# Eight-core encoder block on Trainium2: squares summed on TensorE, root read from PSUM, one projection lagged, dt from raw fp32 weights

### What is the reference?

```python
mod = (c @ ada_w[l] + ada_b[l])[:, None, :]
shift_mix, scale_mix, gate_mix, shift_mlp, scale_mlp, gate_mlp = jnp.split(mod, 6, axis=-1)
h = rms_norm(x, norm_mix_g[l]) * (1.0 + scale_mix) + shift_mix   # x * rsqrt(mean(x*x) + eps) * g
(..., ssm_z, ssm_xbc, ssm_dt, gate_logits) = _split(h @ w_in[l], IN_SPLITS)
# ssm_xbc -> causal 4-tap convolution, silu;  ssm_dt (16 columns) -> softplus(. + dt_bias)
...
```

### What does the change do?

Six things change together. (1) TensorE takes each squared tile by itself, in eight matmuls with a column of ones that accumulate over the tiles in PSUM; VectorE's adds go. (2) `x_scaled` reads the spread inverse root directly in PSUM (`tr`), without ScalarE's copy to `maps`; the first `mix_rows` moves behind the spread. (3) The first tile is scaled before the second gain, and weight unit 0 and 1 are loaded after mix pieces 1 and 5 instead of before pieces 0 and 4. (4) In the loop over tiles conv1 runs two tiles behind conv0. (5) dt is one plain fp32 product of raw weights (16 columns, stored twice to fill 32) with the scaled x, in two parts of four column groups of TensorE, one ahead of the last conv0 tile, one after conv1; the shift's part is a small product of its own (`dt_shifts`), added as a bias when ScalarE copies dt out. (6) The split of the dt weights on VectorE goes, and the final summing matmul takes 128 rows instead of 32. (Semaphore names are left out of the diff.)

```diff
--- before.py
+++ after.py
@@ -185,7 +185,7 @@
         negmask = sb("negmask", [P, P])
         ones = sb("ones", [P, P])
         eps = sb("eps", [P, 1])
-        w_dt = sb("w_dt_parts", [P, KT, 2, HEADS], F32R)
+        dt_shift = sb("dt_shift", [P, 1])
         mod = sb("mod", [P, MODS])
         a_mix = sb("a_mix", [P, KT])
         a_mlp = sb("a_mlp", [P, KT])
@@ -204,7 +204,7 @@
         id_ = con[:, K_ID:K_ID + P]
         tri = con[:, K_TRI:K_TRI + P]
         low = con[:, K_LOW:K_LOW + P]
-        sum_parts = con[0:2 * HEADS, K_SUM:K_SUM + HEADS]
+        sum_parts = con[:, K_SUM:K_SUM + HEADS]
         group_rows = con[:, K_SEL:K_SEL + 1]
         c_sb = par[:, C_C:C_C + KT]
         valid = par[:, C_VALID:C_VALID + NB]
@@ -224,7 +224,9 @@
         st = ctx.enter_context(nc.psum_tensor("st", [P, T], F32))
         st0, ms = st[:, 0:HALF], st[:, HALF:T]
         mix_columns = ms[:, MODS:MODS + 2 * KT]
-        rstd = maps[:, 0, :]
+        rstd = tr[:]
+        w_dt = ybuf[:, HALF:HALF + 2 * KT * HEADS].rearrange("p (k h) -> p k h", k=KT)
+        dt_shift_sum = st[:, HALF - 1:HALF]
 
         mix_buffers = [swb[:], bias[:], raw[:, 2], raw[:, 3]] + [ring[:, n] for n in range(ADA_RING)]
@@ -324,9 +326,9 @@
                 sp.dma_start(area[:, k, :], x_in[k]).then_inc(x_in_s[k], 16)
             sp.dma_start(con[:], con_in).then_inc(S["con_in"], 16)
             sp.dma_start(ybuf[:, 0:4 * HD], lam_in).then_inc(S["lam_in"], 16)
-            sp.dma_start(ybuf[:, HALF:HALF + KT * HEADS], dt_in).then_inc(S["wdt_in"], 16)
+            sp.dma_start(ybuf[:, HALF:HALF + 2 * KT * HEADS], dt_in).then_inc(S["wdt_in"], 16)
             for q in range(MIX_PIECES):
-                if q in (0, 4):
+                if q in (2, 6):
                     sp.dma_start(raw_unit(q // 4), w_in[q // 4]).then_inc(raw_loaded(q // 4)[0], 16)
                 mix_piece(q)
             for n in (2, 3):
@@ -453,19 +455,20 @@
                 mm.then_inc(S["mix_cols"], 1)
 
             pe.wait_ge(S["ready"], 2)
-            pe.wait_ge(S["sq_used"], KT)
-            for c in range(NB):
-                mm = pe.matmul(ms[:, c:c + 1], maps[:, 2, c * P:(c + 1) * P], ones[:, 0:1], start=True, stop=True)
-            mm.then_inc(S["ms_ready"], 1)
-            pe.wait_ge(S["par_in"], 16)
-            mix_rows(0)
+            for k in range(KT):
+                pe.wait_ge(S["sq_ready"], k + 1)
+                for c in range(NB):
+                    mm = pe.matmul(ms[:, c:c + 1], maps[:, 1 + k % 2, c * P:(c + 1) * P], ones[:, 0:1],
+                                   start=k == 0 and c == 0, stop=k == KT - 1 and c == NB - 1)
+                mm.then_inc(S["sq_used"], 1)
 
             pe.wait_ge(S["root_inverted"], 1)
             pe.wait_ge(S["con_in"], 16)
             for c in range(NB):
                 mm = pe.matmul(tr[:, c * P:(c + 1) * P], rms[:, 2, c:c + 1].to_broadcast([P, P]), id_, start=True, stop=True)
-                if c % 4 == 3:
-                    mm.then_inc(S["root_spread"], 1)
+            mm.then_inc(S["root_spread"], 1)
+            pe.wait_ge(S["par_in"], 16)
+            mix_rows(0)
             mix_turn(0)
             mix_rows(1)
             mix_turn(1)
@@ -501,36 +504,47 @@
             def whole(i):
                 return 0, 0, T
 
-            def dt_window(ks):
-
-                if ks[0] == 0:
-
-                    pe.wait_ge(S["rstd_ready"], 2)
-                    pe.wait_ge(S["wdt_split"], 2)
-                for k in ks:
-                    for t, x in enumerate((h_hi, h_lo)):
-                        for a in (0, HALF):
-                            mm = pe.matmul(tr[0:2 * HEADS, a:a + HALF], w_dt[:, k].rearrange("p a h -> p (a h)"),
-                                           x[:, k, a:a + HALF], start=k == 0 and t == 0, stop=k == KT - 1 and t == 1)
-                if ks[-1] == KT - 1:
-                    mm.then_inc(S["dt_summed"], 1)
+            def dt_part(b):
+
+                pe.wait_ge(S["x_scaled"], KT)
+                pe.wait_ge(S["wdt_in"], 16)
+                for a in (0, HALF):
+                    for i in range(MIX_GROUPS):
+                        k, g = b * MIX_GROUPS + i, 32 * i
+                        mm = pe.matmul(tr[g:g + 32, a:a + HALF], w_dt[:, k, :], area[:, k, a:a + HALF],
+                                       start=b == 0, stop=b == 1, tile_position=(0, g))
+                mm.then_inc(S["dt_summed"], 1)
+
+            def dt_shifts():
+
+                pe.wait_ge(S["mix_rows"], KT)
+                pe.wait_ge(S["mix_taken"], KT)
+                for k in range(KT):
+                    g = 32 * (k % MIX_GROUPS)
+                    pe.matmul(dt_shift_sum[g:g + 32], w_dt[:, k, :], mod[:, k:k + 1],
+                              start=k < MIX_GROUPS, stop=k >= KT - MIX_GROUPS, tile_position=(0, g))
 
 
             first_half, second_half = range(0, KT // 2), range(KT // 2, KT)
             for k in range(KT):
                 if k + 2 < KT:
                     mix_rows(k + 2)
+                if k == KT - 1:
+                    dt_part(0)
                 columns_job("conv0", whole, window_ready, range(k, k + 1))
                 if k + 2 < KT:
                     mix_turn(k + 2)
-                columns_job("conv1", whole, None, range(k, k + 1))
-                dt_window(range(k, k + 1))
+                if k >= 2:
+                    columns_job("conv1", whole, None, range(k - 2, k - 1))
+            columns_job("conv1", whole, None, range(KT - 2, KT))
+            dt_shifts()
+            dt_part(1)
             columns_job("conv2", whole, None, first_half)
 
             pe.wait_ge(S["con_in"], 16)
             pe.wait_ge(S["dt_saved"], 1)
             for c in range(NB):
-                mm = pe.matmul(st[:, c * HEADS:(c + 1) * HEADS], area[0:2 * HEADS, 4, c * P:(c + 1) * P], sum_parts,
+                mm = pe.matmul(st[:, c * HEADS:(c + 1) * HEADS], area[:, 4, c * P:(c + 1) * P], sum_parts,
                                start=True, stop=True)
             mm.then_inc(S["dt_done"], 1)
             columns_job("conv2", whole, None, second_half)
@@ -912,7 +926,7 @@
                 act.wait_ge(x_in_s[k], 16)
                 if k >= 2:
                     act.wait_ge(S["sq_used"], k - 1)
-                act.activation(maps[:, k % 2, :], area[:, k, :], ACT.Square).then_inc(S["sq_ready"], 1)
+                act.activation(maps[:, 1 + k % 2, :], area[:, k, :], ACT.Square).then_inc(S["sq_ready"], 1)
             def mix_taken(j):
 
                 act.wait_ge(S["mix_fed"], 2 * j + 2)
@@ -925,16 +939,9 @@
                 hi(split[0])
                 split[0] += 1
 
-            next_hi()
             act.wait_ge(S["ms_taken"], 1)
             root(rms[:, 1, :], rms[:, 0, :], D, S["root_ready"])
-
             mix_taken(0)
-            act.wait_ge(S["sq_used"], KT)
-            for n in range(2):
-                half = slice(n * HALF, (n + 1) * HALF)
-                act.wait_ge(S["root_spread"], n + 1)
-                act.activation(rstd[:, half], tr[:, half], ACT.Copy).then_inc(S["rstd_ready"], 1)
 
             def window_hi(k):
@@ -944,6 +951,7 @@
             mix_taken(1)
             next_hi()
             window_hi(0)
+            next_hi()
             window_hi(1)
             for k in range(2, KT):
                 mix_taken(k)
@@ -960,6 +968,8 @@
                 name = f"conv{i}"
                 hi_to(name)
                 act.wait_ge(S["edge_done"], i + 1 if i < 8 else i + 2)
+                if i == 0:
+                    act.wait_ge(S["dt_summed"], 1)
                 if i >= 2:
                     act.wait_ge(S["turned"], i - 1)
                 if i in (2, 3):
@@ -990,8 +1000,10 @@
 
             tap(0)
             tap(1)
-            act.wait_ge(S["dt_summed"], 1)
-            act.activation(area[0:2 * HEADS, 4, :], tr[0:2 * HEADS, :], ACT.Copy).then_inc(S["dt_saved"], 1)
+            act.wait_ge(S["dt_summed"], 2)
+            act.activation(dt_shift[:], dt_shift_sum, ACT.Copy).then_inc(S["dt_shift_taken"], 1)
+            act.wait_ge(S["dt_shift_taken"], 1)
+            act.activation(area[:, 4, :], tr[:], ACT.Identity, bias=dt_shift[:, 0:1]).then_inc(S["dt_saved"], 1)
 
             act.wait_ge(S["lam_dots"], 2)
             act.activation(lam[:, 2:4], lam[:, 0:2], ACT.Exp).then_inc(S["lam_exps"], 1)
@@ -1265,20 +1277,7 @@
             dve.wait_ge(S["par_in"], 16)
             own.mark(ts(a_da[:], par[:, C_SUBLN:C_SUBLN + 1], DA_OUT, None, ALU.mult))
             own.mark(ts(negsink[:], par[:, C_SINK:C_SINK + SW_HEADS], -1.0, None, ALU.mult))
-            for k in range(KT):
-                dve.wait_ge(S["sq_ready"], k + 1)
-                if k == 0:
-                    dve.tensor_copy(maps[:, 2, :], maps[:, 0, :]).then_inc(S["sq_used"], 1)
-                else:
-                    dve.wait_ge(S["sq_used"], k)
-                    tt(maps[:, 2, :], maps[:, 2, :], maps[:, k % 2, :], ALU.add).then_inc(S["sq_used"], 1)
```

(24 more changed lines are left out.)

### What does the profiler show before the change?

The page is one execution under the profiler, slowest core; times in us unless marked ns, Lnnn a source line. Parts: engine busy times, 40 slices in busy tenths (PEclk is TensorE's granted clock), DMA queues, the critical chain, the costliest instruction groups (busy, mean ns, idle before and its releaser), DMA issues.

```text
span 595.9 us, 7084 instructions; the slowest of 8 cores (586.8 to 595.9 us)
## 1 busy us (share of the span) xinstructions
PE 515.3 (86%) x2738; PEld 420.7 (71%) x2738; DVE 407.6 (68%) x420; ACT 287.3 (48%) x374; POOL 196.9 (33%) x77
## 2 busy tenths in 40 slices
PE   0579959989989999499999999996967878888985
PEld 0557748868778988388888888775856657767764
DVE  3465668775886988924354535479379769999985
ACT  4432342352412316164436457365845578677763
POOL 0000241163351436610223013013474426446543
PEclk9979979989999999699999999998979979999999
DMA  7994282607584464512555116265588767789970
GB/s 245 326 309 140 81 252 94 254 29 273 187 284 148 170 213 139 178 45 97 177 176 175 38 35 224 72 241 215 150 281 306 261 206 269 263 299 316 312 258 35
DMA packets 32145, 115.79 MB, mean 194 GB/s; under 512 B 3568, under 2 KB 4080, under 8 KB 31984
## 3 DMA queue, kind: packets, MB, share of 16 engines
q1 hardware_dynamic: 31104, 111.93, 55.9%
q10 hardware_dynamic: 1008, 3.41, 1.8%
HBM read 114.80 MB, written 0.52 MB: 194 GB/s over the span
## 4 chain that ended last, share of the span: by engine, by line
PE 59%; DVE 25%; DMA 6%; ACT 5%; issue 4%; SPq 1%; POOL 0%; ACTq 0%; DVEq 0%
PE acc L397 21%; PE acc L416 16%; DVE w_lo L1251 9%; PE acc L730 7%; DVE ring L1298 3%; DMA raw<-w_stream 3%; DVE ring L1301 2%; ACT w_hi L884 2%; DMA area<-x_t 2%; DVE area L1370 2%; PE st L763 1%; PE st L440 1%; DMA ring<-ada_pieces 1%; DVE ring L1732 1%; PE st L713 1%
## 5 line engine op out<-in xcount | busy, mean ns | idle before, releaser
L364 POOL TENSOR_TENSOR w_lo<-raw,w_hi 128x1024 fp32r<-128x1024 f32 x54 | 143.9, 2676 | 347.3 <-ACT w_hi L884 347.3
L884 ACT ACTIVATE w_hi<-raw 128x1024 fp32r<-128x1024 f32 x100 | 104.1, 1059 | 75.7 <-PE acc L416 32.7
L416 PE MATMUL acc<-w_hi,h_hi 128*128 128x512 f32 x256 | 107.4, 419 | 18.6 <-DVE w_lo L1251 7.1
L416 PE MATMUL acc<-w_hi,h_lo 128*128 128x512 f32 x256 | 102.9, 402 | 0.0
L416 PE MATMUL acc<-w_lo,h_hi 128*128 128x512 f32 x256 | 102.7, 401 | 0.0
L1251 DVE TENSOR_TENSOR w_lo<-raw,w_hi 128x1024 fp32r<-128x1024 f32 x46 | 72.5, 1598 | 22.4 <-ACT w_hi L884 22.1
L397 PE MATMUL acc<-h_hi,w_hi 128*128 128x512 f32 (+1 forms) x240 | 79.0, 406 | 8.2 <-DVE area L1370 6.4
L397 PE MATMUL acc<-h_lo,w_hi 128*128 128x512 f32 (+1 forms) x240 | 76.3, 394 | 0.0
L397 PE MATMUL acc<-h_hi,w_lo 128*128 128x512 f32 (+1 forms) x240 | 75.7, 392 | 0.0
L416 PEld LDWEIGHTS acc<-w_hi,h_hi 128*128 128x128 f32 x256 | 50.3, 196 | 34.7 <-issue 11.3
L397 PEld LDWEIGHTS acc<-h_hi,w_hi 128*128 128x128 f32 x240 | 45.4, 198 | 17.9 <-DVE area L1370 6.9
(11 more groups left out here) (280 smaller groups left out, 745.2 us busy)
## 6 DMA issues: line engine op xcount, KB each, us to landing
raw<-w_stream SPq DMA_DIRECT2D x100, 512.0 KB, 5.1
ring<-ada_pieces SPq DMA_DIRECT2D x32, 512.0 KB, 5.1
area<-w_stream SPq DMA_DIRECT2D x30, 512.0 KB, 5.9
maps<-w_stream SPq DMA_DIRECT2D x16, 512.0 KB, 5.7
area<-x_t SPq DMA_DIRECT2D x8, 512.0 KB, 10.0
ring<-mix_pieces SPq DMA_DIRECT2D x8, 512.0 KB, 14.2
swb<-w_stream SPq DMA_DIRECT2D x8, 512.0 KB, 6.5
raw<-mix_pieces SPq DMA_DIRECT2D x4, 512.0 KB, 14.6
```

Of the source, the lines that this page charges most:

```text
L364: pool.tensor_tensor(w_lo[:, n % SPLIT], raw_unit(n), w_hi[:, n % SPLIT].bitcast(F32), ALU.subtract).then_inc(S["lo_pool"], 1)
L416: mm = pe.matmul(result(name)[:, 0:HALF], tile_of(x, k), wt[:, n % SPLIT, w], start=i == 0 and kk == 0 and t == 0, stop=n == units[-1] and ...
L884: act.activation(w_hi[:, n % SPLIT], raw_unit(n), ACT.Copy).then_inc(S["hi_ready"], 1)
```

### How fast was the old version?

| | before |
|---|---|
| time, median of 3 | 597.87 us (596.56 to 598.74) |
| the profiled execution's own time | 597.85 us |
| its span, slowest core | 595.9 us |
| spans of the eight cores | 586.8 to 595.9 us |
| granted TensorE clock, mean of a core | 0.954 to 0.966 |
| TensorE / VectorE / ScalarE / GpSimd busy | 515.3 / 407.6 / 287.3 / 196.9 us |
| share of the chain that ended last | PE 59%, DVE 25%, DMA 6%, ACT 5%, issue 4% |

### What did the forecast say?

Until 83 us the chain runs through the start, then TensorE's 5.4 us a tile, with VectorE's 4.3 us round next. Start and loop give 7 us, conv2's first half 1.5, together 8.5: 589.5 us, between 585 and 595.5.

### Did it help?

Slower: a run takes 1.0% more time than it did.

The changed kernel is slower: 603.7 us against 597.2 us, both the median of four executions. The ratio of its runs to those of the kernel before is 1.0100, 95% interval 1.0068 to 1.0132, that is about 6 us more. The profiled execution took 601.98 us; its spans are 593.1 to 600.2 us.

What follows compares the result with a forecast made beforehand.

Steps and rivals of the forecast that it cites:

- falls behind at first and catches up: Start: TensorE sums eight squared tiles arriving every 1.6 us, slow then fast, ending where it was, near 24 us.
- the half price: Start: a tile of squares costs about half of 3.55 us once TensorE is fast.
- The rival: Start: TensorE stays slow through the squares, ending at 36 us, 12 us late; time about 602 us; slower 0.06.
- The start, apart from the squares: Before the first product tile: the PSUM read and the new order gain 1 to 2 us.
- The loop: Loop over tiles: VectorE's round limits the pace, from 5.4 to about 4.4 us a tile, gaining 5 to 6 us.
- dt parts in four column groups: Ahead of conv2: four column groups make dt about 4 us instead of 7.4, all inside the gap.
- Table, tap and conv2: After the loop: they follow the last scaling, which comes 7 us earlier.
- The gap ahead of conv2: TensorE's idle time before conv2, 6.4 us, shrinks, with dt inside it.
- conv2's first half: conv2: its slow 8.4 us may return to 5.6, worth up to 2.8 us; 1.5 counted.

### Why was the prediction wrong?

The forecast was 589.5 us, 8.5 us less than before; the kernel takes 603.7 us, 6 us more than before.

**The main cause.** The squares on TensorE hold back the start by 10.7 us, and they do it because the engine runs them at its slow clock from the first to the last: 128 records (two to an fp32 matmul), 27.4 us, 3.41 us a tile, where 1.84 to 1.95 us is what the same tile took where dense matmuls, of 512 columns each, had brought the clock up just before. The first clock change in the trace of the changed kernel is a rise at 38.0 to 42.3 us, behind the squares on all eight cores. Put alone into the kernel before, this part makes it 10.6 us slower (ratio 1.0177, 1.0132 to 1.0222). Taken out of the changed kernel, with all the rest kept, the time is 590.6 us (ratio 0.9884, 0.9845 to 0.9923), so the rest of the change is a gain of 7 us. The step that failed is that TensorE, summing the squares, "falls behind at first and catches up": the prediction let it reach its fast pace within them, which put the sum's end at 24 us; it came at 35 us.

**What was wrong with that step.** In the kernel before, TensorE was busy from 20.9 us on and fast within 10 us (the clock rises at 27.5 to 30.4 us), and the prediction took "busy" for what had made it fast. In between it had changed its work: feeding matmuls of 128 columns (32 records) and the spread of the root, 128 columns too. Of the squares' own kind, a weight load of 128 columns for one column of data, that page shows one run of 16, all slow from first (344 ns) to last (353 ns). No row showed such work getting fast, and the sum needed it to. (Even at the half price, 1.78 us a tile, it could not have caught up with tiles that arrive every 1.6 us; from 8 us on, one slow tile and seven at half price give the 24 us.) The runs then showed that this work does not only fail to raise the clock but lets it go: with five dense matmuls ahead, the squares started at 20 records in 2 us with a granted clock of 1.00, and 3.9 to 5.5 us after the first of them the clock fell to 0.50, with 11 records in 2 us, on all eight cores, on five of them without any idle time of TensorE. With the same sum turned round, ones as weights and the squares moving, 512 columns a load, the clock rose in the middle of it and the time was 595.3 us (the median), ratio 0.9919 to the kernel before. Whether it is the weight loads or the few columns behind each that leave the clock low no run separates, since that run changed both.

The Trainium skill, "TensorE: Matmul & The Clock Gate", section "What's actually happening", says that the default state is throttled and that activity releases it, by how busy the engine has been. Read by the busy row of the profile, the trace does not agree: 27.4 us without a gap stayed at the slow pace. The measurement decides.

**The rival was named and underpriced.** "If TensorE stays slow through the squares, eight times 3.55 us from 8 us on ends at 36 us, 12 us late", with 602 us. That is what happened: 35.2 us and 603.7 us. It got 0.06, though the only rows of this very work spoke for it.

**The start, apart from the squares: also wrong, by little.** 1 to 2 us were expected from the PSUM read and the new order. With the adds back on VectorE the first product tile starts 0.8 us later than before (36.9 against 36.1 us, medians). The sum itself is read 0.3 us later. From there the medians of the pieces say where the gain went. The spread of the root starts 1.0 us earlier, because the first feeding no longer stands ahead of it. But it takes 3.78 us instead of 3.32, at the slow clock right behind one-column matmuls. From its end to the first scaling it is 3.05 us instead of 2.78: ScalarE's copy is gone, but the feeding now stands there. And the low part of the first tile starts 3.08 us after its scaling instead of 2.50, because the low part of weight unit 0 now stands between the two on VectorE. These are readings of one profile each; no run undid them one by one.

**The loop: right in size, not in what limits it.** 5 to 6 us were expected from conv1 two tiles behind and dt taken out, down to VectorE's pace of about 4.4 us a tile. Measured 4.45 us for the last two tiles, but there TensorE sets the pace: feeding 1.0, conv0 1.6, turn 0.3 and conv1 1.5 us in a row without a gap, the 5.4 us of before less the 0.9 of dt, while VectorE waits 0.3 us for the turn. Where VectorE does not wait, on the two tiles ahead of these, a tile takes 4.1 to 4.2 us. From the first product tile to the last scaling it is 31.3 us before, 25.6 after and 25.2 with the adds back on VectorE (differences of medians), 5.7 and 6.1 us less. Each of the two dt parts in four column groups takes 1.9 us, as reckoned (about 4 us in all instead of 7.4).

**Table, tap and conv2: right.** From the last scaling to conv2 it is 14.7 us before, 15.1 after. The gap ahead of conv2 did shrink, from 4.5 to 7.4 us before to 0.5 to 3.2 us after, and with it the slow clock behind it: conv2's first half took 7.9 us before, 6.3 after, 5.6 with the adds back on VectorE (medians, to the small matmul that follows), up to 2.3 us where up to 2.8 had been named and 1.5 counted.

**The sum with the right size.** Without the squares: start -0.8, loop 6.1, conv2's first half 2.3, which makes 7.6 us by the stages, 7.3 by the medians at the end of that half (89.9 and 82.6 us) and 6.9 by the time. With them the first product tile is 11.2 us late, the loop gives back 5.7, the way to conv2 costs 0.4 and its first half gives 1.6: 4.3 us of loss, 4.4 by the medians at that place, and 6.0 (4.1 to 7.9) by the time. The 1.6 us between them lie inside the interval and are not pinned to a stage; the medians of the eight spans differ by 5.5 us, so about 1 us of them comes behind this place.

### What carries over to other kernels?

Do not price a reduction that is moved to an idle TensorE by how busy the engine will look. In these runs fp32 matmuls with one column to each weight load stayed at half speed or fell back to it, and the same sum with the data as the moving operand rose to full speed. Take the price from rows of the same kind of work after the same kind of work; if the only such rows are slow, that is the likely case, and the fast price is the one that needs evidence. In a change of several parts, run each part that carries a large term alone: here five parts together gain 7 us and one loses 11 us alone and 13 us among the others.

### What did the runs show of the hardware?

- A busy TensorE can lose its clock. With five dense matmuls ahead of the squares it went from a granted clock of 1.00 to 0.50 (2.4 and 1.2 GHz) at 11.8 to 14.0 us, while 100% busy with one-column matmuls and their loads (on five of the eight cores), and from 20 to 11 of the same records in 2 us.
- One 512-column matmul (1.10 us fast, 2.05 us slow) behind each 16 such records did not prevent it (the clock fell at 11.2 to 17.3 us) or undo it before the squares were over (it rose at 44.1 to 49.7 us).
- In these profiles the clock row and column read 1.00 from the start up to the first recorded change, whatever the real pace. In the changed kernel they read 1.00 through 27.4 us of squares at 3.41 us a tile, and the first recorded change is a rise. The kernel with dense matmuls ahead has 1.00 with 20 records in 2 us and 0.50 with 11. At the start of a run the length of a known instruction tells the clock, not that row.
